# Mixture of experts on one core: tokens gathered at full precision, 128 slots at a time, and a weight ring of 21 single matrices

## The edit

The normed tokens stay one F32 matrix `hn`; their split into a high and a low part on ScalarE and GpSimd is gone. The gather matmuls are F32 with 128 columns. The first half of a step's slots is gathered at its head, the second half in two parts behind the gate and up matmuls of the first half (`second_slots`). The ring has 21 places of one matrix instead of ten of two; the added place `ring_last` lies where buffers of the split were, and late mixer buffers are refilled one matrix at a time. TensorE waits for each matrix by itself. Below is the core of the diff: changed lines, with hunk headers.

```diff
@@ -49,8 +49,7 @@
-UNITS = 6
-RING = 10
+RING = 21
@@ -73,7 +72,7 @@
-QUAD_UNITS = 6
+QUAD_UNITS = 12
@@ -87,20 +86,20 @@
-    return quad, (GATE, UP, DOWN_ROWS if rows_quad(quad) else DOWN)[m // 2], m % 2
+    return quad, (GATE, UP, DOWN_ROWS if rows_quad(quad) else DOWN)[m // 4], m // 2 % 2, m % 2
...
-    quad, part, second = quad_part(n)
+    quad, part, second, j = quad_part(n)
     if part == DOWN_ROWS:
-        return [QUAD * quad + j for j in range(QUAD)]
-    return [QUAD * quad + 2 * second + j for j in range(2)]
+        return [QUAD * quad + 2 * j, QUAD * quad + 2 * j + 1]
+    return [QUAD * quad + 2 * second + j]
...
-    return sum(16 * (4 if quad_part(m)[1] == DOWN_ROWS else 2) for m in range(n % RING, n + 1, RING))
+    return sum(16 * len(unit_places(m)) for m in range(n % RING, n + 1, RING))
@@ -110,7 +109,10 @@
 LOW = 6
+HIGH = 18
+LAST_PLACE = RING - 1
@@ -218,17 +220,15 @@
-        ring_high = sb("ring_high", [P, 2 * (RING - 1 - LOW), PANEL], F32, moe_mem)
+        ring_high = sb("ring_high", [P, HIGH - 2 * LOW, PANEL], F32, moe_mem)
...
-        hn_hi = sb("hn_hi", [P, TC, D], F32R, moe_mem)
-        with ExitStack() as alias:
-            hg = sb("hg", [P, TC, D], F32, alias)
-        hn_lo = sb("hn_lo", [P, TC, D], F32R, moe_mem)
-        xslot = sb("xslot", [P, KC, QUAD * SLOTS], F32, moe_mem)
+        ring_last = sb("ring_last", [P, PANEL], F32, moe_mem)
+        hn = sb("hn", [P, TC, D], F32, moe_mem)
+        xslot = sb("xslot", [P, 2, KC, P], F32, moe_mem)
@@ -397,6 +395,12 @@
+        GATHERS = KC // 2 + 2
+
+        def first_gather(c):
+            return ps[:, 4 + c % 2, 0:2 * P]
@@ -407,9 +411,11 @@
-            if u == RING - 1:
-                return extra
-            return ring[:, 2 * u:2 * u + 2, :] if u < LOW else ring_high[:, 2 * (u - LOW):2 * (u - LOW) + 2, :]
+            if u == LAST_PLACE:
+                return ring_last[:, :]
+            if u >= HIGH:
+                return extra[:, u - HIGH, :]
+            return ring[:, u, :] if u < 2 * LOW else ring_high[:, u - 2 * LOW, :]
@@ -443,20 +449,18 @@
-            def load_unit(n, quarters=range(4), experts=None):
-
-                _, part, second = quad_part(n)
+            def load_unit(n, experts=None):
+
+                _, part, second, _ = quad_part(n)
                 experts = experts or unit_places(n)
                 dst, full = unit(n), ex_full[n % RING]
-                for quarter in quarters:
-                    j = quarter // 2
-                    if part == DOWN_ROWS:
-                        src = w_down[0, bass.ds(experts[quarter], 1), :, :].rearrange("a (f p) n -> p (a f) n", p=P)
-                        sp.dma_start(dst[:, j, quarter % 2 * D:(quarter % 2 + 1) * D], src[:, second, :]).then_inc(full, 16)
-                    elif quarter % 2 == 0:
-
-                        src = {GATE: w_gate, UP: w_up, DOWN: w_down}[part][0, bass.ds(experts[j], 1), :, :]
-                        sp.dma_start(dst[:, j, :], src.rearrange("a (p k) n -> p (a k n)", p=P)).then_inc(full, 16)
+                if part == DOWN_ROWS:
+                    for j in range(2):
+                        src = w_down[0, bass.ds(experts[j], 1), :, :].rearrange("a (f p) n -> p (a f) n", p=P)
+                        sp.dma_start(dst[:, j * D:(j + 1) * D], src[:, second, :]).then_inc(full, 16)
+                else:
+                    src = {GATE: w_gate, UP: w_up, DOWN: w_down}[part][0, bass.ds(experts[0], 1), :, :]
+                    sp.dma_start(dst, src.rearrange("a (p k) n -> p (a k n)", p=P)).then_inc(full, 16)
@@ -503,26 +507,30 @@
-                if K_RNN <= k < K_GA:
-                    load_unit((k - K_RNN) // 4, ((k - K_RNN) % 4,))
-                if K_YB - 1 <= k < K_WOUT - 1:
-                    load_unit(LOW, (k - K_YB + 1,))
+                if K_RNN <= k < K_GA and (k - K_RNN) % 2 == 0:
+                    load_unit((k - K_RNN) // 2)
+                if k in (K_YB - 1, K_YB + 1):
+                    load_unit(2 * LOW + (k - K_YB + 1) // 2)
...
-                    load_unit(LOW + 1, (2 * (k - K_WOUT + 1),))
+                    load_unit(2 * LOW + 2 + k - K_WOUT + 1)
...
-            load_unit(LOW + 2)
-            for p in (1, 3):
+            for n in (2 * LOW + 4, 2 * LOW + 5):
+                load_unit(n)
+            for p in range(SEG):
                 sp.wait_ge(pe_wout, 2 * (p + 1))
-                for s in (HI_SLOT + p, MIX_SLOT + p):
-                    load_unit(s // 2)
+                for n in (HI_SLOT + p, MIX_SLOT + p):
+                    load_unit(n)
             sp.wait_ge(pe_h_in, 1)
-            load_unit(RING - 1)
+            for n in (HIGH, HIGH + 1):
+                load_unit(n)
+            sp.wait_ge(dve_hg, 2 * SEG)
+            load_unit(LAST_PLACE)
@@ -618,13 +626,6 @@
-            for half in range(2):
-                cols = slice(half * D // 2, (half + 1) * D // 2)
-                for tc in range(TC):
-                    gp.wait_ge(act_hn, half * TC + tc + 1)
-                    gp.tensor_tensor(hn_lo[:, tc, cols], hg[:, tc, cols], hn_hi[:, tc, cols].bitcast(F32),
-                                     ALU.subtract).then_inc(gp_hn, 1)
@@ -843,11 +844,8 @@
-                    act.activation(hg[:, tc, cols], hg[:, tc, cols], ACT.Copy, scale=stat[:, 6 + tc:7 + tc]
+                    act.activation(hn[:, tc, cols], hn[:, tc, cols], ACT.Copy, scale=stat[:, 6 + tc:7 + tc]
                                    ).then_inc(act_scaled, 1)
-                for tc in range(TC):
-                    act.wait_ge(act_scaled, half * TC + tc + 1)
-                    act.activation(hn_hi[:, tc, cols], hg[:, tc, cols], ACT.Copy).then_inc(act_hn, 1)
@@ -867,17 +865,27 @@
-                        act.wait_ge(pe_gather, g * (KC // 2) + (c + 1))
-                        act.activation(xslot[:, 2 * c:2 * c + 2, :].rearrange("p a b -> p (a b)"), ps[:, 4 + c % 2, :],
+                        act.wait_ge(pe_gather, g * GATHERS + (c + 1))
+                        act.activation(xslot[:, 0, 2 * c:2 * c + 2, :].rearrange("p a b -> p (a b)"), first_gather(c),
                                        ACT.Copy).then_inc(act_xslot, 1)
+
+                    def second_slots(half):
+                        act.wait_ge(pe_gather, g * GATHERS + (KC // 2 + 1 + half))
+                        act.activation(xslot[:, 1, KC // 2 * half:KC // 2 * (half + 1), :].rearrange("p a b -> p (a b)"),
+                                       ps[:, 7, :], ACT.Copy).then_inc(act_xslot, 1)
...
+                        if pair == 0:
+                            second_slots(0)
...
+                        if pair == 0:
+                            second_slots(1)
@@ -1571,28 +1579,38 @@
-            pe.wait_ge(gp_hn, TC)
+            pe.wait_ge(act_scaled, TC)
...
-                def block_unit(b, part, second):
+                def block_unit(b, part, second, j):
                     n = block_experts(b)[0] // QUAD * QUAD_UNITS
-                    n += [quad_part(n + m)[1:] for m in range(QUAD_UNITS)].index((part, second))
+                    n += [quad_part(n + m)[1:] for m in range(QUAD_UNITS)].index((part, second, j))
...
+                def gather(dst, pair, c):
+                    for tc in range(TC):
+                        last = pe.matmul(dst, hn[:, tc, c * P:(c + 1) * P],
+                                         sel[:, tc, pair * P:(pair + 1) * P].bitcast(F32),
+                                         start=(tc == 0), stop=(tc == TC - 1))
+                    return last
+
+                def second_slots(half):
+                    for c in range(KC // 2 * half, KC // 2 * (half + 1)):
+                        last = gather(ps[:, 7, c % 4 * P:(c % 4 + 1) * P], 1, c)
+                    last.then_inc(pe_gather, 1)
...
-                        pe.wait_ge(act_xslot, g * (KC // 2) + (c // 2 - 1))
+                        pe.wait_ge(act_xslot, g * GATHERS + (c // 2 - 1))
                     if c == KC // 2:
-                        pe.wait_ge(gp_hn, 2 * TC)
-                    for t, (part, tc) in enumerate([(a, b) for a in (hn_hi, hn_lo) for b in range(TC)]):
-                        last = pe.matmul(ps[:, 4 + c // 2 % 2, c % 2 * T:(c % 2 + 1) * T], part[:, tc, c * P:(c + 1) * P],
-                                         sel[:, tc, :], start=(t == 0), stop=(t == 2 * TC - 1))
+                        pe.wait_ge(act_scaled, 2 * TC)
+                    last = gather(first_gather(c // 2)[:, c % 2 * P:(c % 2 + 1) * P], 0, c)
@@ -1610,23 +1628,26 @@
-                        w = [block_unit(b, part, second).rearrange("p a (k n) -> p a k n", n=FE) for second in seconds]
+                        w = []
                         for k in range(KC):
                             if pair == 0 and part == 0 and k in (0, KC - 2):
-                                pe.wait_ge(act_xslot, g * (KC // 2) + KC // 2 - (k == 0))
+                                pe.wait_ge(act_xslot, g * GATHERS + KC // 2 - (k == 0))
```

(42 more changed lines are left out.)

## What the kernel has to compute

```python
D_MODEL, SEQ, N_EXPERTS, D_EXPERT = 1024, 256, 32, 256
...
h = h + token_mixer(rms_norm(h, g_mix[l]), ...)
h = h + hierarchical_moe(rms_norm(h, g_ffn[l]), ...)
return rms_norm(h, g_final)
...
# hierarchical_moe: t is (256, 1024), combine is (256, 32), zero but for two experts a token
for e in range(N_EXPERTS):
    hid = jax.nn.silu(t @ w_gate[e]) * (t @ w_up[e])
    out = out + combine[:, e:e + 1] * (hid @ w_down[e])
```

## The kernel as it stood

| | before |
|---|---|
| median of 3 runs | 458.86 us (458.52 to 463.53) |
| profiled execution | 457.65 us, span 455.9 us |
| busy: PE, PE weight loads | 91%, 74% of the span |
| busy: DVE, ACT, POOL | 51%, 42%, 36% |
| read from HBM | 141.91 MB, 314 GB/s over the span |

### Its profile

The page is one execution under the profiler, slowest core; times in us unless marked ns, Lnnn a source line. Parts: engine busy times, 40 slices in busy tenths (PEclk is TensorE's granted clock), DMA queues, the critical chain, the costliest instruction groups (busy, mean ns, idle before and its releaser), DMA issues.

```text
span 455.9 us, 8985 instructions
## 1 busy us (share of the span) xinstructions
PE 416.2 (91%) x3554; PEld 338.1 (74%) x3554; DVE 232.1 (51%) x528; ACT 191.1 (42%) x284; POOL 163.8 (36%) x109
## 2 busy tenths in 40 slices
PE   7999999999999899999999899999457968997993
PEld 7899999999999899999976366556124644663851
DVE  3579999999999944884465321212101101121014
ACT  4674556657987759546265012103100200121004
POOL 6589888883999995006221000000000000000001
PEclk9999999999999999999999899999967988998998
DMA  8986777754455577878877999999999999999982
GB/s 274 296 230 208 274 271 273 274 181 138 112 188 181 183 276 276 293 263 303 346 294 314 415 423 418 418 423 408 420 421 422 417 424 420 421 419 420 417 344 92
DMA packets 58160, 143.52 MB, mean 315 GB/s; under 512 B 4821, under 2 KB 43741, under 8 KB 46857
## 3 DMA queue, kind: packets, MB, share of 16 engines
q1 hardware_dynamic: 58104, 142.96, 82.2%
q10 hardware_dynamic: 16, 0.00, 0.0%
HBM read 141.91 MB, written 1.05 MB: 314 GB/s over the span
## 4 chain that ended last, share of the span: by engine, by line
PE 53%; SPq 22%; DMA 15%; issue 4%; DVE 3%; ACT 1%; POOLq 0%; DVEq 0%; ACTq 0%
PE ps L1402 15%; PE ps L1400 15%; PE ps L1401 15%; DMA ring<-in_w_down 14%; SPq L459 10%; SPq L455 6%; SPq L477 5%; PE ps L1665 3%; DMA ring<-in_w_in 2%; PE ps L1618 2%; PE ps L1448 2%; SPq L494 1%; DVE ring_r L923 1%; PE ps L1594 0%; ACT ring_r L671 0%
## 5 line engine op out<-in xcount | busy, mean ns | idle before, releaser
L618 POOL TENSOR_TENSOR ring_r<-ring,ring_r 128x1024 fp32r<-128x1024 f32 x58 | 146.4, 2554 | 57.8 <-ACT ring_r L671 57.8
L1400 PE MATMUL ps<-u_hi,ring_r 128*128 128x256 f32 x368 | 104.4, 284 | 2.3 <-issue 1.2
L1402 PE MATMUL ps<-u_hi,ring_r 128*128 128x256 f32 x368 | 104.1, 283 | 0.0
L1401 PE MATMUL ps<-u_lo,ring_r 128*128 128x256 f32 x368 | 103.1, 280 | 0.0
L999 DVE SCALAR_TENSOR_TENSOR ps<-cpad,par,ps 128x256 f32<-128x256 f32 x232 | 92.0, 480 | 1.1 <-ACT ps L698 1.1
L631 POOL TENSOR_TENSOR hres<-xslot,ring 128x512 f32<-128x512 f32 x1 | 1.3, 1269 | 210.5 <-ACT xslot L905 210.5
L671 ACT ACTIVATE ring_r<-ring 128x2048 fp32r<-128x2048 f32 x35 | 67.1, 1917 | 18.7 <-DMA ring<-in_w_rnn_out 8.8
L1400 PEld LDWEIGHTS ps<-u_hi,ring_r 128*128 128x128 f32 x368 | 69.1, 188 | 2.7 <-issue 2.6
L1401 PEld LDWEIGHTS ps<-u_lo,ring_r 128*128 128x128 f32 x368 | 70.0, 190 | 0.0
L1402 PEld LDWEIGHTS ps<-u_hi,ring_r 128*128 128x128 f32 x368 | 68.8, 187 | 0.0
L1618 PE MATMUL ps<-ring,xslot 128*32 128x256 f32 (+1 forms) x640 | 48.3, 418 | 11.9 <-DMA ring<-in_w_gate 8.1
(11 more groups left out here) (274 smaller groups left out, 749.9 us busy)
## 6 DMA issues: line engine op xcount, KB each, us to landing
ring<-in_w_in SPq DMA_DIRECT2D x24, 1024.0 KB, 5.7
ring<-in_w_up SPq DMA_DIRECT2D x24, 1024.0 KB, 20.9
ring<-in_w_gate SPq DMA_DIRECT2D x16, 1024.0 KB, 11.8
ring<-in_w_down SPq DMA_DIRECT2D x16, 1024.0 KB, 13.8
ring_high<-in_w_gate SPq DMA_DIRECT2D x12, 1024.0 KB, 22.8
ring_high<-in_w_down SPq DMA_DIRECT2D x8, 1024.0 KB, 22.9
ring<-in_w_down SPq DMA_DIRECT2D x16, 512.0 KB, 20.2
ring<-in_w_rnn_out SPq DMA_DIRECT2D x4, 1024.0 KB, 4.9
```

The costliest lines, as they stand in the source:

```text
L618: gp.tensor_tensor(ring_r[:, MIX_SLOT + k % SEG, cols], ring[:, MIX_SLOT + k % SEG, cols], ring_r[:, HI_SLOT + k % SEG, cols].bitcast(F32) ...
L1400: pe.matmul(dst, w_hi(k), x_hi(k), start=(k == 0), stop=False)
L1401: pe.matmul(dst, w_hi(k), x_lo(k), start=False, stop=False)
L1402: last = pe.matmul(dst, w_lo(k), x_hi(k), start=False, stop=(k == KC - 1))
```

## Expected

The prediction took the kernel to be bound by transfers, with DMA full at 428 GB/s from 255 us. 458.9 - 2.4 (added matrix) - 0.3 (first gather) = 456.2 us, range 453.6 to 459.6.

## Measured

Run time went up by 1.5%.

| | before | after |
|---|---|---|
| median | 459.08 us (4 runs) | 466.10 us (465.29 to 468.43, 4 runs) |
| profiled execution, span | 457.65 us, 455.9 us | 465.97 us, 463.0 us |
| read from HBM | 141.91 MB, 314 GB/s | 141.91 MB, 309 GB/s |
| busy: PE, PE weight loads | 91%, 74% | 93%, 76% |

The ratio of after to before is 1.0154 (95% interval 1.0117 to 1.0192): the kernel became slower by 7.0 us. The bytes are the same; the transfers stood still in a place where they had not before.

A forecast was written before the change was run, and what follows sets the result against it.

The forecast's parts named there:

- One more matrix lands in the gap before the transfers saturate: At 245 to 255 us, before the DMA queue stays full, the added place takes one more matrix: 2.4 us gained.
- the first gather gives 0.3: At the first gather, which stays about as long, at most 0.4 us shorter: 0.3 us counted as gain.
- The gather costs TensorE 38 to 44 us instead of 32.7: All gather matmuls: 320 full-precision records take about 38 us, perhaps 44 with switching, against 16.7 plus 16.0 us before.
- The last transfer was issued 18 us before it landed; with such a queue ahead, TensorE's few us are absorbed: Behind the gate and up matmuls: the added gather time, a few us, is hidden by an 18 us transfer queue.
- A ring of 21 places gives more lead than one of 20: Weight ring, 20 to 21 matrices of 1 MB: capacity sets the early gap's end; the added matrix is 2.45 us.
- The other side: Two wide groups return places 2 to 4 us later each, queue empties: about 463 us; no chance of its own given.
- The end is unchanged: After the last w_down lands: 1.97 us of down matmuls and the same tail as before.

## Looking back

### Why the prediction was wrong

The main cause of the slowdown is the restart of the ring's numbering after every 48 matrices, which TensorE, with a longer gather, now reached 4.2 us late. With 21 places the first loads of the second half wait for the last six matrices of the first half (48 mod 21), where with ten pairs they waited for the last eight (24 mod 10, in pairs). The transfers ran dry at 315 to 335 us, where the trace before shows them full: 16.30 MB instead of 20.91 MB were moved from 300 to 350 us, 11 us of transfer time at 0.42 MB per us. With the ring numbered through all 96 matrices, and TensorE's work left as it is in the changed kernel, it took 455.59 us instead of 466.10 and moved 20.86 MB in that stretch. So without the restart this lateness of TensorE costs nothing; whether the restart loses time without the lateness was not run.

The forecast was 456.2 us, in a range of 453.6 to 459.6; the time was 466.1. Step by step:

- *One more matrix lands in the gap before the transfers saturate, worth 2.4 us, and the first gather gives 0.3.* This held, though a part of the gap only moved to 235 to 240 us: 20.49 MB were moved from 200 to 260 us instead of 19.25, and the first gate matmuls started at 244.97 us instead of 245.35. Without the restart the changed kernel is 3.1 us faster than the kernel before without it (455.59 against 458.68 us); that pair differs in the rest of the change too.
- *The gather costs TensorE 38 to 44 us instead of 32.7.* The first figure held (39.96 us), the second was misread. It adds up the busy times of two groups that take turns and overlap; the line as a whole kept TensorE busy for 20.65 us. So the gather cost 19.3 us more and not 5 to 11, and what was to be absorbed was more than a few us: by the gate matmuls of step 2, 7.6 us of gather had been added (19.97 us against 12.42), and TensorE started them 4.2 us later (314.41 us against 310.21).
- *The last transfer was issued 18 us before it landed; with such a queue ahead, TensorE's few us are absorbed.* This step failed. The 18 us are the lead at the end of the kernel, and I took them for the lead everywhere. Where the second half of the weights begins, the lead is not what the ring holds but what the restart lets out: four w_gate matrices landed 10.5 us after issue before the change and 5.5 us after it. The trace before could have said so: its chain of waits goes through a transfer that lands at 323.86 us, 6.6 us after the up matmuls (317.3 us) whose end lets the next matrices be issued, so the margin there was 6.6 us and not 18; and the diff changes the remainder that fixes the order of the waits. The change used this margin up from both sides: the up matmuls ended 4.2 us later, at 321.45 us, and the transfers were 1.2 MB, 3.0 us, ahead. What they then let out, 2 MB, lasted 5 us, but the next matrices came free only at 332.1 us, with the end of the down matmuls.
- *A ring of 21 places gives more lead than one of 20.* True where a load waits for the matrix 21 loads earlier, false at the restart: there the remainder counts. With one place less, so that the remainder is 8 again, the kernel got faster, 462.14 us, though the gap before the transfers saturate then takes back its matrix (19.06 MB from 200 to 260 us).
- *The other side: the wide groups hand places back 2 to 4 us later each and the queue runs dry, about 463 us.* This came nearest: TensorE was 4.2 us late after step 1, and the queue did run dry. But lateness alone does not do it: with the ring numbered through, TensorE took the same 69.4 us from its first gate matmuls to those of step 2, and the transfers stayed full.
- *The end is unchanged.* The last down matmuls take 2.00 us instead of 1.97.

What the slower gather adds is real but hangs on the restart. With a rounded gather of 30.2 us in the changed kernel, 463.02 us were measured, 3.1 us less than with 39.96 us; the remaining 7.4 us against 455.59 match the 3.1 MB by which the transfers still fell short. With 20 places and the rest of the change kept, the kernel took 3 us longer than before the change (462.14 against 459.09), and 20 places numbered through were not tried with it. A gather of 20.65 us on 21 places was not tried either. An estimate from the trace before says that it would have lost little: the transfer that lands at 323.86 us and 2 MB behind it last until some 328.9 us, or 325.9 with the transfers 3.0 us ahead, and the down matmuls that let out more ended at 325.9 us. By this estimate it takes both, the restart and the late TensorE. How the 10.5 us divide between depth and gather is known only as far as these runs go: the two act together, since the late TensorE cost time only where the queue hung on its last matmuls.

### What to carry to other kernels

A ring's lead is not its size: where the numbering restarts, it is the count modulo the places, and changing the number of places by one changes that remainder. Before forecasting that a slower engine is absorbed, find for each stretch the matmul whose end releases the next load, and compare that time with the time at which the queue runs out; a lead read at the end of the kernel says nothing of the middle. Before adding up the busy times of two groups, look whether they overlap; here 16.7 and 16.0 us were 20.65 us together. If one more place does not divide well, number the ring through the whole stream, or take fewer places.

### What the runs showed of the hardware

A matmul of 128 x 128 weights and 128 columns took 0.25 us in full precision (39.96 us for 160, two records each) and 0.126 us in the rounded type (30.2 us for 240): a factor of two. The Trainium skill, "FP8 and Floating Point Precision", section "TensorE Precision Notes", gives true FP32 four passes through the array; no duration of these matmuls shows a factor of four against the rounded type.

The rounded matmul of 256 columns took 0.129 us (20.65 us for 160), so halving its columns saved nothing to speak of. Each record took about 0.125 us with 128 columns as with 256, and each came with a weight load of its own; the weight loads kept their part of the engine busy for 19.42 of the 20.65 us and for 36.92 of the 39.96. It fits that the number of weight loads and not of columns set the time of these gathers, but no run tests it alone; if it is so, these durations do not test the four passes.
